# A decoder block on one core: two thirds of a conditioning product move from the opening stage to the pooling stage

**Profile.** How to read it: one execution, slowest core, us unless ns; L and a number is a source line. 1 busy time by engine, 2 the same in 40 slices (tenths; PEclk the granted TensorE clock), 3 DMA queues, 4 the chain that set the end, 5 groups by cost and what they waited for, 6 DMA issues and landing times. The chain is left out here.

```text
span 2024.5 us, 25626 instructions
## 1 busy us (share of the span) xinstructions
PE 1867.4 (92%) x8941; PEld 1233.7 (61%) x8941; DVE 924.2 (46%) x1153; ACT 520.2 (26%) x946; POOL 496.0 (24%) x477
## 2 busy tenths in 40 slices
PE   4779989999998999889999999896899999999993
PEld 1368768877876887668788888686433333333331
DVE  1546655674568366737623132644423323333233
ACT  2323422441244134313311111311011111111112
POOL 0011720261046005400000000100344444434441
PEclk7989999999999999989999999897799999999997
DMA  8722312222132213221122221544999999799995
GB/s 338 265 86 68 102 48 63 78 84 76 43 94 60 73 52 108 71 98 42 52 74 64 61 73 31 178 148 144 419 408 373 395 400 395 274 389 396 401 381 177
DMA packets 176957, 358.31 MB, mean 177 GB/s; under 512 B 16916, under 2 KB 100580, under 8 KB 173796
## 3 DMA queue, kind: packets, MB, share of 16 engines
q1 hardware_dynamic: 153572, 304.15, 40.4%
q0 software_dynamic: 14064, 28.77, 5.2%
q10 hardware_dynamic: 9232, 24.14, 3.8%
HBM read 335.21 MB, written 29.90 MB: 180 GB/s over the span
## 5 line engine op out<-in xcount | busy, mean ns | idle before, releaser
L104 PE MATMUL p_pair<-p_hT_hi,p_w_hi 128*128 128x512 f32 x1024 | 416.0, 406 | 21.2 <-POOL p_w_lo L562 18.5
L105 PE MATMUL p_pair<-p_hT_lo,p_w_hi 128*128 128x512 f32 x1024 | 400.8, 391 | 0.0
L106 PE MATMUL p_pair<-p_hT_hi,p_w_lo 128*128 128x512 f32 x1024 | 400.6, 391 | 0.0
L1831 PE MATMUL p_up<-p_ring,p_xT 128*64 128x512 f32 x1504 | 334.6, 597 | 0.7 <-ACT p_xT L1732 0.7
L104 PEld LDWEIGHTS p_pair<-p_hT_hi,p_w_hi 128*128 128x128 f32 x1024 | 193.5, 189 | 70.0 <-issue 31.8
L1831 PEld LDWEIGHTS p_up<-p_ring,p_xT 128*64 128x64 f32 x1504 | 104.3, 137 | 197.6 <-issue 196.5
L105 PEld LDWEIGHTS p_pair<-p_hT_lo,p_w_hi 128*128 128x128 f32 x1024 | 193.6, 189 | 44.5 <-issue 6.7
L106 PEld LDWEIGHTS p_pair<-p_hT_hi,p_w_lo 128*128 128x128 f32 x1024 | 193.4, 189 | 41.5
L1842 PE MATMUL p_y<-p_w,p_sT 128*64 128x512 f32 x768 | 175.4, 598 | 1.0 <-ACT p_sT L1740 1.0
L1775 DVE SCALAR_TENSOR_TENSOR p_th<-p_th,p_up 128x256 f32<-128x256 f32 x47 | 19.8, 421 | 335.2 <-ACT p_th L1736 335.2
L1784 DVE COPY p_w<-p_ring 128x1024 f32<-128x1024 f32 x188 | 130.7, 695 | 37.3 <-PE p_y L1842 37.1
(11 more groups left out here) (328 smaller groups left out, 2679.5 us busy)
## 6 DMA issues: line engine op xcount, KB each, us to landing
p_ring<-in_w SPq DMA_DIRECT2D x384, 512.0 KB, 15.2
p_raw<-in_w_in SPq DMA_DIRECT2D x64, 512.0 KB, 3.9
p_ada<-in_ada_w SPq DMA_DIRECT2D x24, 1024.0 KB, 7.3
p_seg<-acs_rows ACTq DMA_DIRECT2D x32, 512.0 KB, 4.4
p_x<-in_x SPq DMA_DIRECT2D x16, 512.0 KB, 10.6
p_raw<-in_w_branch_ssd SPq DMA_DIRECT2D x16, 512.0 KB, 3.4
p_exp_l<-exp_rows ACTq DMA_DIRECT2D x56, 128.0 KB, 3.0
acc_ssd<-p_acc SPq DMA_DIRECT2D x8, 512.0 KB, 2.6
```

The source lines that it names most:

```text
L104: pe.matmul(out, hi, rhs_hi, start=start, stop=False)
L105: pe.matmul(out, hi, rhs_lo, start=False, stop=False)
L106: return pe.matmul(out, lo, rhs_hi, start=False, stop=stop)
L1831: mm = pe.matmul(ps_up[h * BLOCK:(h + 1) * BLOCK].rearrange("t (m n) -> t m n", m=2), xT[:, k % 4, k // 4], w[:, :, h], start=(k == 0), st ...
```

**Old kernel.**

| | before |
|---|---|
| median of three runs | 2028.39 us (2021.49 to 2028.71) |
| the profiled execution, its own time | 2026.14 us |
| its span in the trace | 2024.5 us |
| PE busy | 1867.4 us (92%) |
| DVE busy | 924.2 us (46%) |
| ACT / POOL busy | 520.2 / 496.0 us (26% / 24%) |
| opening stage | 0 to about 104 us |
| PE busy from 48 to 73 us | 24.71 of 25 us |
| PE busy from 84 to 110 us | 7.56 of 26 us |
| moved by DMA | 358.31 MB |

**Task.**

```python
mod = jax.nn.silu(c) @ ada_w[l] + ada_b[l]                 # (1, 1024) @ (1024, 6144)
sh1, sc1, g1, sh2, sc2, g2 = jnp.split(mod[:, None, :], 6, axis=-1)
h = rmsnorm(x, norm1_g[l]) * (1.0 + sc1) + sh1
x = x + g1 * mixer(h, ...)     # projections, pooling branch, SSD branch, u, u @ w_out
h = rmsnorm(x, norm2_g[l]) * (1.0 + sc2) + sh2
x = x + g2 * hier_moe(h, ...)
# in mixer:
y_pool = multiscale_pool(xp, pool_w, pool_scale)
u = g_pool * (y_pool @ w_branch_pool) + g_ssd * (y_ssd @ w_branch_ssd)
```

**Patch.** The 16 tiles behind the first eight are no longer fetched and multiplied in the opening stage, and their bias and result rows are gone from there too. The pooling stage issues them from GpSimd's queue into three buffers that lie over parts of `ypT_hi` and `ypT_lo` not written yet; TensorE multiplies two tiles behind each of the eight "x" steps, into the two banks that held the sums of squares. DVE adds the bias in its last "x" step, GpSimd stores the four rows, and DVE waits for the store, since the rows' buffer is written next.

```diff
 # opening stage
-            for n in range(ADA_TILES):
-                f, k = divmod(n, KT)
+            for k in range(KT):
...
-            sp.wait_ge(mod_made, PARTS)
-            for q in range(QUADS):
-                sp.dma_start(quads(dram["mod"])[q:q + 1], mod_rows[q * 32:q * 32 + 1]).then_inc(mod_out, 16)
             sp.wait_ge(rows_out, 16 * (3 * GROUPS + 1))
-            sp.wait_ge(mod_out, 16 * QUADS)
...
                 if k >= 2:
                     raw_step(k - 2)
-                ada_step(KT + k)
...
-            for n in range(2 * KT, 2 * KT + 4):
-                ada_step(n)
             pe.wait_ge(a_made, 1)
...
-            ada_step(2 * KT + 4)
             pe.wait_ge(acs_made, 1)
...
-            for n in range(2 * KT + 5, ADA_TILES):
-                ada_step(n)
 # pooling stage, gpsimd
+            for n in range(ADA):
+                load_ada(n)
+            pool.memset(silu_z[:], 0.0).then_inc(z_cleared, 1)
+            pool.memset(mod_b[:], 0.0).then_inc(z_cleared, 1)
+            pool.wait_ge(z_cleared, 2)
+            pool.tensor_copy(silu_z[:, :, 0:1], kept.silu_c[:].unsqueeze(2)).then_inc(z_made, 1)
+            for q in range(QUADS):
+                pool.dma_start(mod_b[q * 32:q * 32 + 1], quads(a["ada_b"][0:1, 2 * D:])[q:q + 1]).then_inc(mod_b_in, 16)
+            for n in range(ADA, ADA_TILES):
+                pool.wait_ge(ada_used, n - ADA + 1)
+                load_ada(n)
+            pool.wait_ge(mod_made, PARTS)
+            for q in range(QUADS):
+                pool.dma_start(quads(dram["mod"])[q:q + 1], mod_rows[q * 32:q * 32 + 1]).then_inc(mod_out, 16)
             pool.wait_ge(yl_made, KT)
 # pooling stage, vector, behind d_lo
+                    if m == KT - 1:
+                        dve.wait_ge(mod_b_in, 16 * QUADS)
+                        dve.wait_ge(ada_used, ADA_TILES)
+                        for f in range(PARTS):
+                            dve.tensor_tensor(mod_rows[:, f], ps_sq[f][:], mod_b[:, f], ALU.add).then_inc(mod_made, 1)
+                        dve.wait_ge(mod_out, 16 * QUADS)
 # pooling stage, tensor
+            def ada_step(n):
+                f, k = divmod(n, KT)
+                if n == 0:
+                    pe.wait_ge(z_made, 1)
+                    pe.wait_ge(var_made, 1)
+                pe.wait_ge(ada_in[n % ADA], 16 * (n // ADA + 1))
+                for q in range(QUADS):
+                    mm = pe.matmul(ps_sq[f][q * 32:(q + 1) * 32, :], silu_z[:, k, :], ada[n % ADA][:, q * HALF:(q + 1) * HALF],
+                                   start=(k == 0), stop=(k == KT - 1))
+                mm.then_inc(ada_used, 1)
...
+                if kind == "x":
+                    ada_step(2 * m)
+                    ada_step(2 * m + 1)
```

More of the change, by code:

```diff
@@ L139, in phase_start @@
     QUADS = 4
[L140 to L144, removed]
+    mod_rows = sb("mod_rows", [P, HALF])
     h_tmp = sb("h_tmp", [P, 2, T])
@@ L181, in phase_start @@
         ps_cols = ps("cols")
-        ps_ada = [ps("ada0"), ps("ada1")]
+        ps_ada = ps("ada")
         ps_t = [[ps("t00"), ps("t01")], [ps("t10"), ps("t11")]]
@@ L190, in phase_start @@
         ada_in = [sem(f"ada_in{i}") for i in range(ADA)]
-        ada_done, first_made, mod_made = sem("ada_done"), sem("first_made"), sem("mod_made")
-        b_cleared, mod_b_in, mod_out = sem("b_cleared"), sem("mod_b_in"), sem("mod_out")
+        ada_done, mod_made = sem("ada_done"), sem("mod_made")
         z_cleared, exp_rows_made = sem("z_cleared"), sem("exp_rows_made")
@@ L214, in _ @@
             sp.dma_start(rows_b[32:48, :], a["ada_b"][0, 0:2 * D].rearrange("(j p) -> j p", p=P)).then_inc(par_in, 16)
-            def quads(row):
-                return row.rearrange("o (f q n) -> (o q) f n", f=PARTS, q=QUADS)
-            for n in range(ADA_TILES):
-                f, k = divmod(n, KT)
-                if n == ADA:
+            for k in range(KT):
+                if k == ADA:
                     for i in range(TT):
@@ L225, in _ @@
                     sp.dma_start(a_log[:], a["a_log"][0].partition_broadcast(P)).then_inc(wdt_in, 16)
-                if n == KT:
-                    sp.wait_ge(b_cleared, 1)
-                    for q in range(QUADS):
[L229 to L233, removed]
+                if k >= ADA:
+                    sp.wait_ge(ada_done, k - ADA + 1)
+                sp.dma_start(ada[:, k % ADA], a["ada_w"][0, k * P:(k + 1) * P, 0:2 * D]).then_inc(ada_in[k % ADA], 16)
             sp.wait_ge(rows_made, 2)
@@ L254, in _ @@
             pool.memset(kept.ident[:], 0.0).then_inc(memsets, 1)
-            pool.memset(mod_b[:], 0.0).then_inc(b_cleared, 1)
             pool.memset(kept.tri[:], 1.0).then_inc(memsets, 1)
@@ L330, in _ @@
             dve.wait_ge(ada_done, KT)
-            dve.tensor_copy(mod_first[:], ps_ada[0][:]).then_inc(first_made, 1)
+            dve.tensor_copy(mod_rows[:], ps_ada[:]).then_inc(mod_made, 1)
             dve.wait_ge(sh_summed, 1)
@@ L342, in _ @@
                                   ALU.subtract).then_inc(h_split, 1)
[L344 to L349, removed]
             dve.wait_ge(dt_done, 1)
@@ L382, in _ @@
             dve.tensor_copy(small_g[:, :, TT:, :], by_g[:, :, TT:, :]).then_inc(by_group, 1)
-            mod_add(1)
         @blk.tensor
@@ L391, in _ @@
             pe.wait_ge(c_made, 1)
-            def ada_step(n):
-                f, k = divmod(n, KT)
-                pe.wait_ge(ada_in[n % ADA], 16 * (n // ADA + 1))
+            for k in range(KT):
+                pe.wait_ge(ada_in[k % ADA], 16 * (k // ADA + 1))
                 for q in range(QUADS):
-                    mm = pe.matmul(ps_ada[f % 2][q * 32:(q + 1) * 32, :], silu_z[:, k, :],
-                                   ada[:, n % ADA, q * HALF:(q + 1) * HALF], start=(k == 0), stop=(k == KT - 1))
+                    mm = pe.matmul(ps_ada[q * 32:(q + 1) * 32, :], silu_z[:, k, :], ada[:, k % ADA, q * HALF:(q + 1) * HALF],
+                                   start=(k == 0), stop=(k == KT - 1))
                 mm.then_inc(ada_done, 1)
-            for n in range(KT):
-                ada_step(n)
             pe.wait_ge(consts_made, 4)
-            pe.wait_ge(first_made, 1)
+            pe.wait_ge(mod_made, 1)
             for j in range(2 * KT):
                 q, at = j // 4, j % 4 * P
-                mm = pe.matmul(ps_cols[:, 256 + j:257 + j], mod_first[:, at:at + P], kept.ident[:, q * 32:q * 32 + 1],
+                mm = pe.matmul(ps_cols[:, 256 + j:257 + j], mod_rows[:, at:at + P], kept.ident[:, q * 32:q * 32 + 1],
                                start=True, stop=True)
@@ L926, in phase_pool @@
     edge = sb("edge", [P, PAD])
+    silu_z = sb("silu_z", [P, KT, 32])
+    ADA, QUADS, PARTS = 3, 4, 2
+    late = start + KT * T * 4
+    ada = [sb(f"ada{i}", [P, QUADS * HALF], at=at) for i, at in enumerate((start, start + 8 * D, late))]
+    mod_b, mod_rows = (sb(n, [P, PARTS, HALF], at=late + at) for n, at in (("mod_b", 8 * D), ("mod_rows", 12 * D)))
     at = u_at = sb.at
@@ L975, in phase_pool @@
             ("gb_done", "gate_read", "br_read", "tb_used", "u_made", "seq", "seq2"))
+        ada_in = [sem(f"ada_in{i}") for i in range(ADA)]
+        ada_used, z_made, z_cleared, mod_b_in, mod_made, mod_out = (sem(n) for n in
+            ("ada_used", "z_made", "z_cleared", "mod_b_in", "mod_made", "mod_out"))
+        ADA_TILES = PARTS * KT
         blk = ctx.enter_context(nc.Block())
@@ L1010, in _, with quads, load_ada @@
                       allow_small_or_imprecise_dtypes=True).then_inc(iota_made, 1)
+            def quads(row):
+                return row.rearrange("o (f q n) -> (o q) f n", f=PARTS, q=QUADS)
+            def load_ada(n):
+                f, k = divmod(n, KT)
+                first = 2 * D + f * (QUADS * HALF)
+                pool.dma_start(ada[n % ADA][:], a["ada_w"][0, k * P:(k + 1) * P, first:first + QUADS * HALF]
+                               ).then_inc(ada_in[n % ADA], 16)
+            for n in range(ADA):
[12 more added lines that the diff above has]
+                pool.dma_start(quads(dram["mod"])[q:q + 1], mod_rows[q * 32:q * 32 + 1]).then_inc(mod_out, 16)
             pool.wait_ge(yl_made, KT)
```

**Predicted.** TensorE was taken to bound both places the change touches. About 10 us less in the opening stage and 20 us more in the pooling stage made 2028.4 - 10 + 20 = 2038 us, range 2026 to 2047.

**Outcome.** Run time stayed within half a per cent, up by 0.45%.

| | before | after |
|---|---|---|
| median, seven runs each | 2025.80 us (2021.49 to 2028.71) | 2034.62 us (2032.92 to 2036.38) |
| span of the profiled execution | 2024.5 us | 2034.2 us |
| ratio of after to before | | 1.0045, 95% interval 1.0036 to 1.0054 |
| opening stage ends | 103.77 us | 95.52 us |
| first SSD instruction to first instruction of the pooling stage | 787.63 us | 786.75 us |

What follows compares the result with a forecast made beforehand.

Steps and rivals of the forecast that it cites:

- one full stretch: Opening stage, while x is transposed: TensorE is full there, as in the pooling stage, busy 98.33 of 100 us.
- the seven tiles beside and behind the step sizes: Opening stage: four tiles in a wait for the step sizes and three beside the row stores give nothing.
- The eight tiles between the transposing steps: Opening stage: each holds TensorE 0.99 us; removing eight gives 6 to 8 us if DVE and ACT keep up.
- What a tile costs in the pooling stage: Pooling stage: 16 tiles at about 0.95 us are 15 us without idle time, 13.5 after the hidden pair.
- The eighth pair: Pooling stage, behind the last x step: the pair fills the 1.7 us wait for d_lo.
- DVE's stand: DVE's last x step: two additions, four store issues and the landing, together about 6 us, nearly all showing.
- The loads at the stage's start: Pooling stage: three 1 MB loads beside the first weight loads may add 1 or 2 us.
- What the opening stage gives back: Opening stage: transposing steps, one tile ahead of later transposes and row stores, about 10 us less in sum.
- the tile before the last transposes: Opening stage, tile at 88.35: takes 1.93 us ahead of transposes the stores need; removing it gives about 1.3.
- the row stores: Opening stage's end: four stores of 2.39 us, partly covered by the 512 KB store ahead, worth about 1.5.
- the second sum: Pooling stage: tiles, DVE's stand and loads at the start, about 20 us more.
- The rival: Opening stage 12 us or more shorter, pairs fill waits, store in 3 us: about 2024 us; over 0.5% faster: chance 0.08.

**Why the prediction was right, and which of its terms were off.**

**The cause.** The kernel is slower because the products of 16 tiles moved from a stage that hid about half of them in TensorE's waits into one that hides only two. Products and loads put into the pooling stage of the kernel before made it 14.7 us slower, and the loads without the products cost nothing (ratio 1.0001). The wait for the store of the rows adds 3.3 us: with that wait moved behind DVE's next three writes, the first gate came 3.34 us earlier. What is left, 1.0 us, is put down to DVE's two additions. Against these 19 us stand about 9 that the opening stage gives back: with the old opening stage in front of the new pooling stage the kernel took 2046.53 us, 19 to 20 above the kernel before.

**Which stage is full.** The prediction said that TensorE's time was taken out of one full stretch, the transposing steps, and put into another, and that the seven tiles beside and behind the step sizes had been hidden. That held. The eight tiles between the transposing steps cost 7.27 us before, and a ninth 0.28; fourteen have their full price now.

**What a tile costs in the pooling stage.** Predicted from four tiles in 3.64 us: 0.95 each, 13.5 us for those that show. Measured 2.09 us for a pair, 14.6 for seven. The rest of about a tenth of a microsecond for each tile lies at the two ends of a pair. These are the products around the eighth in the changed kernel:

```profile
1002.49 0.39 PE L106 MATMUL p_pair<-p_hT_hi,p_w_lo 128*128 128x512 f32 x1
1002.81 1.92 PE L1177 MATMUL p_sq<-p_ada,p_silu_z 128*32 128x512 f32 x16
...
1004.66 0.50 PE L104 MATMUL p_pair<-p_d_hi,p_w_hi 128*128 128x512 f32 x1
...
1005.00 0.39 PE L105 MATMUL p_pair<-p_d_lo,p_w_hi 128*128 128x512 f32 x1
```

From the product ahead to the pair it is 0.32 us, and from the first product behind the pair to the next 0.34, where such products otherwise come every 0.23 us. The 3.64 us of four tiles in a row hold no such ends. No run shows what part of them comes from the number format and what part from the smaller operand. The Trainium skill, FP8 and Floating Point Precision, section TensorE Precision Notes, says that true fp32 takes four passes through the array, and the Trainium skill, TensorE: Matmul & The Clock Gate, Part 3, that products on different column groups run at the same time. An estimate from these two pages, with 512 columns at 2.4 GHz, is 4 x 512 / 2400 = 0.85 us for a tile of four such products. The trace comes near it: 1.92 us for the two tiles of a pair, and 3.64 for four, so 0.96 and 0.91 each. Only one of the 32 stationary columns holds data; the product takes TensorE's time all the same.

**The eighth pair.** It was to lie in the wait of 1.7 us for d_lo, the low half of DVE's last window result. With loads and products added to the kernel before it cost 0.13 us. Right.

**DVE's stand.** DVE adds the bias and then waits for the store of the four rows. Predicted at about 6 us, nearly all of which shows: additions 1.4, four issues at up to 0.77, landing 2. Measured: additions 1.28, then 3.38 of waiting, and 4.47 us on the path, 0.13 of them the eighth pair's. The term was too large by 1.5 us, since four small stores issue in 2.01 us and not in 3.1, and the last landed about 1.1 us behind its issue.

**The loads at the stage's start.** Predicted to add 1 or 2 us. They added nothing. The second weight tile's high half was begun 6.9 us after the stage's first memset, 5.2 before, but TensorE was still in the first x step. That step began 6.15 us after the memset before and 5.97 after. It ended 0.95 us earlier in the changed kernel, and this is the clock and not the change. The stretch of the step at half clock, before and then after (PE, PEld, DVE, ACT, POOL, PEclk, DMA share, GB/s):

```profile
897.60:902.40 4.80, 4.80 (x12) 3.73 (x13) 3.61 (x4) 2.38 (x3) 0.00 (x0) 0.50 0.70 193
888.60:891.70 3.10, 3.10 (x9) 2.43 (x8) 1.47 (x2) 2.34 (x2) 0.00 (x0) 0.50 0.99 419
```

And with the old opening stage put in front of the same new pooling stage the step ended 19.79 us after the memset, where it was 19.70 before and 18.75 after. With the loads alone added it was 18.81.

**What the opening stage gives back.** Predicted 10 us: 6 to 8 from the transposing steps, 1.3 from the tile before the last transposes, 1.5 from the row stores. Measured in the pair of traces 8.25: 7.27, 0.28 and 1.35, less 0.65 by which the first transpose came later. Between the four traces with the late tiles in the opening stage (it ended at 102.71 to 105.24 us) and the two without (94.01 and 95.52) the means differ by 9.2. The term that was mis-sized is the 1.3 us. The wait itself shrank by 1.06 us, from 3.71 to 2.65 between the step sizes and the transposes, but the transposes behind it and DVE's copies of them took 0.68 us longer, at half clock (below), and 0.10 went in the stores that follow.

**The sum.** Minus 10 and plus 20 were forecast, though the terms of the second sum, 13.5, about 6 and 1 or 2, add up to 20.5 to 21.5. Minus 9 and plus 19 came. The plus is near its forecast because terms cancel: the tiles 1.1 us more, the stand 1.5 less, the loads 1 or 2 less. The net of 8.8 us lies beside the "about 10". The time itself, 2034.62 us, is 3.4 under the 2038 forecast, and 2.6 of that is the kernel before, whose median is 2025.80 over seven runs and was 2028.39 over the first three. The forecast gave 0.45 to a change within 0.5% and 0.47 to slower by more; the measured 0.45% lies in the first, with an interval (0.36 to 0.54%) that reaches into the second. The rival, a gain by a cheap store and pairs that fill waits at PSUM hand-overs, had the 3.4 us of the store's stand nearly right. But x steps with and without a pair differ by the whole time of the pair, so the pairs filled no wait except the one before the last group product.

**What to carry to other kernels.**

Work moved to a later stage because "only later stages read it" is priced by the two places, not by its deadline. Count how much of it stood in waits where it was, and how much finds a wait where it goes. Here 16 MB of loads moved at no cost, but TensorE's products moved from half hidden to nearly all shown: 14 of 16 tiles. When the place of a store's source is written again soon, put the source where the last of these writes goes and wait for the store only ahead of that one: moving the rows and the wait behind three of DVE's writes took 3.3 us off the path with the same work.

**What the runs showed of the hardware.**

TensorE's leftover work in a stage of waits also had a hand in its clock. These are the busy times by stretch around the step sizes (PE, PEld, DVE, ACT, POOL, PEclk, DMA share, GB/s), of the kernel before:

```profile
78.00:92.20 14.20, 9.89 (x72) 3.79 (x76) 9.03 (x20) 5.99 (x10) 0.00 (x0) 0.88 0.81 326
78.40:86.50 8.10, 4.23 (x40) 1.49 (x40) 6.51 (x14) 4.86 (x6) 0.00 (x0) 1.00 0.74 286
86.90:89.90 3.00, 3.00 (x12) 0.88 (x10) 1.18 (x3) 0.19 (x1) 0.00 (x0) 0.50 1.03 431
90.20:92.20 2.00, 2.00 (x24) 1.10 (x24) 1.34 (x3) 0.26 (x2) 0.00 (x0) 0.99 0.74 307
```

And of the changed kernel:

```profile
71.00:85.20 14.20, 4.72 (x21) 2.78 (x20) 9.12 (x20) 6.28 (x11) 0.00 (x0) 0.68 0.01 2
71.80:79.90 8.10, 0.64 (x8) 0.52 (x8) 6.50 (x14) 4.83 (x6) 0.00 (x0) 0.77 0.01 2
79.90:85.20 5.30, 3.96 (x12) 2.22 (x12) 2.61 (x6) 0.76 (x3) 0.00 (x0) 0.50 0.00 2
```

Before, TensorE was busy for 9.89 us of this work, and the granted clock was 0.88. It fell to 0.50, the 1.2 GHz level, there too, but was back at full when the last transposes began. Without the tiles in between TensorE was busy for 4.72 us, the clock was 0.68, and from 79.9 us on it was 0.50 to the end. The last transposes then took 1.04 and 1.06 us for each half, 0.61 and 0.60 before. From their start to DVE's last copy of them 2.61 us passed, 1.93 before: 0.68 us of what the missing tile gave was taken back. The other traces agree: over the same 14.2 us the clock was 0.88 in all four with the tiles in the opening stage and 0.68 in both without. The Trainium skill, TensorE: Matmul & The Clock Gate, Part 1, says that the throttled state is the default and that activity releases it; the trace agrees, with 4.23 us of TensorE's time in the 8.1 us ahead of the sums at a granted clock of 1.00 before, and 0.64 us at 0.77 after.

Large loads beside small ones lengthen the small ones' way: with the 1 MB loads from GpSimd's queue, the 512 KB weight loads took 6.8 us to land in the changed kernel and 4.7 with the loads alone added to the kernel before, 4.1 without. With the loads alone the x steps took 87.28 us, as before, so it had no price here.
